# A six-layer transformer forward pass on one core: the order of four pieces of work is changed

## The chip, the cores and the metric

The kernel runs on one core of one Trainium2 chip, alone. The metric is device time in microseconds (us) of one execution. The core has a matrix engine (TensorE, in the profile PE, with its weight loads as PEld), a vector engine (DVE), a scalar engine (ACT), GpSimd (POOL) and SyncE (SP), which here only issues the loads of weights. Each engine runs a program of its own from top to bottom; engines wait for each other through semaphores.

## The reference, cut to what matters

Four layers over 256 rows of 1024 numbers, of the kinds A, B, C and A, and after them two layers of another block, with a final norm. Of the first block:

```python
for i in range(DEPTH):                      # kinds A, B, C, A
    q, k, v, ..., qm = split_cols(x @ w_in, ...)   # kind A has also qi, wi, ki
    q, k = apply_rope(q, cos, sin), apply_rope(k, cos, sin)
    # A: each query attends to the top 64 keys by an indexer's scores
    # B: three dilated groups; C: plain causal attention at this length
    mix = dsa_attention(...) or dilated_attention(...) or moba_attention(...)
    mk, mv = jnp.split(mem_n @ w_mem_kv[i], 2, axis=-1)
    mo = memory_attention(qm, mk, mv)       # 4 heads against 256 memory rows
    mixed = jnp.concatenate([mix, mo], -1) @ w_out[i]
    x = layer_norm(ALPHA * x + mixed, ln1_g[i], ln1_b[i])
    x = layer_norm(ALPHA * x + swiglu(x, w_gate_up[i], w_down[i]), ...)
```

and of the second, two layers of

```python
    mod = c_act @ w_ada + b_ada;  shift, scale, gate = jnp.split(mod, 3, axis=-1)
    h = rms_norm(x, norm_g) * (1.0 + scale) + shift
    rq, rk, rv, rg, sq, sk, sv, sg = split(h @ w_in)
    y_ret = retention(rotary(rq), rotary(rk), rv) * silu(rg)
    # stick-breaking: weights exp(log_beta + suffix sums of log_keep), 8 heads
    y_sb = stick_breaking(sq, sk, sv) * silu(sg)
    x = x + gate * (concatenate([y_ret, y_sb]) @ w_out)
```

All of it is in fp32. (The ";" joins lines, and "..." stands for arguments left out.)

## The kernel before

**Products.** The 256 rows are two row blocks, rb 0 and rb 1, of 128 rows. Every fp32 product is three products of halves: the high half (rounded to the matrix engine's format) and the rest, the low half: L911 is high by high, L912 low weights by high rows, L913 high weights by low rows. Weights come in tiles of 128x2048, loaded by SP into a ring of three raw buffers; ACT rounds a tile to `w_high` (L1234), DVE subtracts to get `w_low` (L1402), and SP issues the next load into a buffer when its low half is done. Five pairs of halves are held. A product leaves its sum in PSUM, and DVE (L1531) or ACT (L1260) copies it out ("evacuates" it); two PSUM buffers are shared by all projections ("gemms"), so a product waits for the evacuation of the one two before it.

**What sets the order.** The class `Plan` writes one list of steps by hand, and every engine's program walks this list and takes its own part of each step. `on` puts the next step of a background generator, and then `split`: the low half of the tile that was rounded last and the rounding of the next. Tiles are halved in the order in which `tile` made them, whatever the order of the products that read them.

**Attention.** In `attention`, after the keys' projection, `some` makes one product of a row block with its evacuation. The product "block" gives the values, "tail" the columns after them: for rb 1 these are memory's queries, which must be turned (transposed by L1051) before the scores (L934). `begin`, called behind the second half of one of the products, takes up the attention units as background. The tiles of the tail are made before those of the values. Behind the first product of layers A stands the background `indexer_work`: rotations of the indexer's parts, its scores, and then eight rounds of a top-8 search (`top8`: L1623 finds eight maxima, L1626 replaces them) for the 64 chosen keys, each a background step; `choose` (L1632, L1634) writes the mask `select_bias`, which the scores read. Rotations of queries and keys (`rope`, L1542 to L1545) are background steps too.

**Hand-over to the second block.** In the last layer's `feed_forward`, `low_aside` gives the low half of one tile (number 229) to GpSimd (L1902). About it stand, on DVE, the norm of rb 0 for the second block (L1739, L1743), whose result PE transposes (L990), then the low half of tile 228, the norm of rb 1 and the low half of tile 230.

**Sticks.** `stick_work` runs four pairs of heads as background: scores (L1177 to L1179), three ACT passes (L1359 to L1363), on DVE the sums to be kept (`sb_keep`: L1799 and two of L1804), then products with a triangular matrix (L1189). `headed` starts the first pair two steps ahead.

**Memory's keys** of layer 0 and the projection of queries share the first 130 us; `proj` says which engine evacuates.

Of the kernel before, what the change touches and what calls it, by code (L numbers as in the profile page):

```python
# [8 lines left out]
F32 = mybir.dt.float32  # L9
# [35 lines left out]
SB_H, SB_D = 8, 64  # L45
# [102 lines left out]
class Plan:  # L148
# [24 lines left out]

    def low(self, count=None, by="low"):

        for _ in range(self.rounded if count is None else count):
            self.add(by)
            self.rounded -= 1

# [203 lines left out]
    def indexer_work(self, layer):  # L383
# [20 lines left out]
        for n in range(TOPK // 8):  # L404
            self.add("top8", (layer, n))
            if n < TOPK // 8 - 1:
                yield
# [49 lines left out]
    def feed_forward(self, layer):  # L457
# [45 lines left out]
        for rb in range(RB):  # L503
# [17 lines left out]
            if rb and layer == LAST:  # L521
                self.low(1)
                self.low(1, "low_aside")
                self.ahead()
            elif rb:
                self.split()
# [22 lines left out]
    def first_layer(self, layer):  # L549
# [10 lines left out]
        def proj(c):  # L560
            by = ("act", "act" if kind == "A" and c < 3 and (layer or c) else "dve")
            return w_in, at, ("proj", c), "half", self.evacuate(("proj", layer, c), by=by)
# [62 lines left out]
    def attention(self, layer, gen, keys, values, tail):  # L625
# [22 lines left out]
        def some(n, tiles, where, sort, hooks):  # L648
            use = self.gemms.take()
            for half in range(2):  # L650
# [3 lines left out]
                hooks[half]()  # L654
        some(0, t, ("proj", layer, 3), "block", [self.on, begin])
        first, second = (0, 1) if kind == "B" else (1, 0)
        some(first, t_tail, ("tail", layer), "tail", [self.on] * 2)
        some(second, t_tail, ("tail", layer), "tail", [self.on] * 2)

# [99 lines left out]
    def stick_work(self, layer):  # L759

        return self.headed([self.stick_breaking(layer, n) for n in range(SB_H // 2)], 2)

    def headed(self, units, steps):

        if steps:
            next(units[0])
            units[0] = self.begun(units[0])
        for _ in range(steps):
            yield
        yield from self.pipelined(units)  # L770

    @staticmethod
    def begun(unit):
        yield
        yield from unit
# [109 lines left out]
    def number(self):  # L885
# [4 lines left out]
        for what, job in self.steps:  # L890
            if what == "high":
                t = next(highs, None)
                if t is not None:
                    steps += [("ada_sum", n) for n in range(done, t)] + [("high", t)]
                    done = t + 1
            elif what in ("low", "low_aside"):
                t = next(lows, None)
                if t is not None:
                    steps.append((what, t))
            else:  # L900
                steps.append((what, job))
        assert done == len(self.tiles) == N_TILES and not self.ada_left and not self.background
        self.steps = steps
        self.aside = [t for what, t in steps if what == "low_aside"]

# [946 lines left out]
def gpsimd_program(pool, K):  # L1852
# [45 lines left out]

    def low_aside(t):
        r, s, w = t % RAW, plan.place[t] % RING, K.width(t)  # L1900
        pool.wait_ge(*K.high.at(t))
        e.tensor_tensor(K.w_lo[:, s, 0:w], K.w_raw[:, r, 0:w], K.w_hi[:, s, 0:w].bitcast(F32),  # L1902
                        ALU.subtract).then_inc(K.taken_aside.hit(t), 1)

    def stats(j):
# [57 lines left out]
    def load_final(_):  # L1963
        pool.wait_ge(*K.modulated.at((DEPTH_2 - 1, 1, 1)))
        e.dma_start(K.shift_row(1), rows(T["final_g_2"])).then_inc(K.ld_final.hit(0, 16), 16)

    pieces = {"load_norm": load_norm, "constants": constants, "low_aside": low_aside, "stats": stats,
              "mem_stats": mem_stats, "ki_stats": ki_stats,
# [26 lines left out]
class Kernel:  # L1995


    def __init__(self, nc, ctx, T, out):
# [138 lines left out]
        self.finished = signal("finished")  # L2137
        self.taken_aside = signal("w_taken_aside")
        self.plan = Plan(self.gemms, self.wide, self.tr)
# [35 lines left out]
    def halved(self, t, whole=False):  # L2175

        if t in self.plan.aside:
            return self.taken_aside.at(t)
        return self.taken.at(t if t or whole else (0, 0))
# [155 lines left out]
```

## Time and profile before

| | |
|---|---|
| median of 3 runs | 1649.32 us (1649.16 to 1650.0) |
| the profiled execution | 1647.88 us |
| its span, from the first to the last instruction | 1646.1 us |
| mean granted clock of TensorE | 0.994 of full speed |
| PE busy | 1592.5 us, 97% |
| DVE busy | 1064.5 us, 65% |
| ACT busy | 722.7 us, 44% |
| POOL busy | 53.6 us, 3% |

PE is busy nearly throughout; 53.6 us of the span it is not, and part of its busy time it ran at a lower clock. So the time of the kernel is PE's products plus the places at which PE waits. Those places are found in the list of PE's waits, and for each of them the timeline of the engine that was waited for tells why it was late.

### The profile page before, as it was taken

How to read it: one execution, taken by the hardware profiler on the slowest of the kernel's cores; microseconds unless marked ns; L12 is line 12 of the kernel's file. 1: busy time of each engine (PE TensorE's matmuls, PEld its weight loads, DVE VectorE, ACT ScalarE, POOL GpSimd, SP SyncE). 2: the span in 40 equal slices, each digit the busy share in tenths (PEclk: the TensorE clock that was granted, in tenths of full speed). 3: DMA queues.
4: the chain of work that ended last, by engine and by line, in shares of the span. 5: the costliest groups of instructions: out<-in, count | busy, mean ns of one | idle time of the engine just before them, and what ended most of it. 6: DMA issues, size and time to landing. Idle time of an engine off the chain costs nothing.

```text
span 1646.1 us, 20172 instructions
## 1 busy us (share of the span) xinstructions
PE 1592.5 (97%) x8388; PEld 1323.8 (80%) x8388; DVE 1064.5 (65%) x1439; ACT 722.7 (44%) x861; POOL 53.6 (3%) x90
## 2 busy tenths in 40 slices
PE   7999999999999999999999999999999989999998
PEld 5898888888878878888888888778888878887976
DVE  5784766647566775575767656847666477556744
ACT  4545444333444433444443443544443334554452
POOL 1100000000000000000000000000100010000000
PEclk9999999999999999999999999999999999999999
DMA  8651466655424766362466644414756536433530
GB/s 267 252 189 69 164 227 235 247 213 179 154 77 166 281 238 247 130 229 78 152 245 233 264 169 164 175 52 151 269 228 250 211 118 228 147 119 124 205 116 26
DMA packets 45035, 299.89 MB, mean 182 GB/s; under 512 B 5444, under 2 KB 5700, under 8 KB 11280
## 3 DMA queue, kind: packets, MB, share of 16 engines
q1 hardware_dynamic: 38736, 278.48, 45.9%
q0 software_dynamic: 5776, 19.01, 3.9%
q8 instruction: 66, 1.08, 0.3%
q10 hardware_dynamic: 432, 1.11, 0.2%
q14 instruction: 25, 0.20, 0.0%
HBM read 296.20 MB, written 2.65 MB: 182 GB/s over the span
## 4 chain that ended last, share of the span: by engine, by line
PE 87%; DVE 9%; issue 2%; DMA 1%; ACT 1%; POOL 0%; SPq 0%; POOLq 0%; DVEq 0%; ACTq 0%
PE psum L911 25%; PE psum L913 25%; PE psum L912 25%; DVE w_low L1402 3%; PE psum L934 3%; PE psum L1125 2%; PE psum L990 2%; PE psum L1137 1%; DMA w_raw<-in_weights 1%; PE psum L1105 1%; PE psum L1051 1%; PE psum L1189 1%; PE psum L1145 1%; DVE arena L1684 1%; DVE work L1743 0%
## 5 line engine op out<-in xcount | busy, mean ns | idle before, releaser
L911 PE MATMUL psum<-w_high,xt_high 128*128 128x512 f32 (+2 forms) x1472 | 576.8, 392 | 16.2 <-DVE w_low L1402 5.0
L1402 DVE TENSOR_TENSOR w_low<-w_raw,w_high 128x2048 fp32r<-128x2048 f32 x240 | 544.9, 2273 | 53.1 <-ACT w_high L1234 52.2
L1234 ACT ACTIVATE w_high<-w_raw 128x2048 fp32r<-128x2048 f32 x241 | 458.8, 1905 | 263.8 <-DMA w_raw<-in_weights 159.4
L913 PE MATMUL psum<-w_high,xt_low 128*128 128x512 f32 (+2 forms) x1472 | 565.8, 384 | 0.0
L912 PE MATMUL psum<-w_low,xt_high 128*128 128x512 f32 (+2 forms) x1472 | 565.0, 384 | 0.0
L911 PEld LDWEIGHTS psum<-w_high,xt_high 128*128 128x128 f32 x1472 | 277.9, 189 | 83.4 <-DVE w_low L1402 10.1
L913 PEld LDWEIGHTS psum<-w_high,xt_low 128*128 128x128 f32 x1472 | 277.9, 189 | 55.8
L912 PEld LDWEIGHTS psum<-w_low,xt_high 128*128 128x128 f32 x1472 | 278.3, 189 | 50.9
L1695 DVE TENSOR_TENSOR arena<-arena,psum 128x256 f32<-128x256 f32 x88 | 37.0, 420 | 216.1 <-ACT arena L1325 215.7
L911 PE MATMUL psum<-w_high,ht_high 128*128 128x512 f32 x352 | 140.9, 400 | 0.0
L913 PE MATMUL psum<-w_high,ht_low 128*128 128x512 f32 x352 | 137.6, 391 | 0.0
L912 PE MATMUL psum<-w_low,ht_high 128*128 128x512 f32 x352 | 137.2, 390 | 0.0
L1325 ACT ACTIVATE arena<-psum 128x256 f32<-128x256 f32 x88 | 33.7, 383 | 231.8 <-PE psum L913 231.8
L1302 ACT ACTIVATE work<-psum,neg_max 128x256 f32<-128x256 f32 (+3 forms) x112 | 49.9, 460 | 72.4 <-DVE neg_max L1651 70.9
L1428 DVE TENSOR_TENSOR xt_low<-psum,xt_high 128x512 fp32r<-128x512 f32 x64 | 42.0, 685 | 55.2 <-ACT xt_high L1242 55.2
L913 PEld LDWEIGHTS psum<-w_high,ht_low 128*128 128x128 f32 x352 | 66.1, 188 | 14.4
L912 PEld LDWEIGHTS psum<-w_low,ht_high 128*128 128x128 f32 x352 | 66.3, 188 | 12.8
L911 PEld LDWEIGHTS psum<-w_high,ht_high 128*128 128x128 f32 x352 | 66.2, 188 | 12.5
L1242 ACT ACTIVATE xt_high<-psum 128x512 fp32r<-128x512 f32 x64 | 36.2, 596 | 79.4 <-PE psum L990 79.0
L1260 ACT ACTIVATE arena<-psum 128x512 f32<-128x512 f32 x48 | 28.6, 595 | 86.2 <-PE psum L913 86.2
L1418 DVE SCALAR_TENSOR_TENSOR arena<-w_raw,c_col,arena 128x512 f32<-128x512 f32 x84 | 63.0, 750 | 2.6
L1897 POOL TENSOR_TENSOR norm_rstd<-norm_rstd,half_neg 128x1 f32<-128x1 f32 (+1 forms) x32 | 19.7, 617 | 1228.9 <-DVE norm_rstd L1472 949.9
(222 smaller groups left out, 1618.0 us busy)
## 6 DMA issues: line engine op xcount, KB each, us to landing
w_raw<-in_weights SPq DMA_DIRECT2D x263, 1024.0 KB, 4.8
norm_params<-in_ln_g POOLq DMA_DIRECT2D x8, 512.0 KB, 4.3
norm_params<-in_ln_b POOLq DMA_DIRECT2D x8, 512.0 KB, 5.8
kv_outside<-arena POOLq DMA_DIRECT2D x3, 512.0 KB, 4.2
mem_kv<-kv_outside POOLq DMA_DIRECT2D x3, 512.0 KB, 3.5
norm_params<-mods_outside POOLq DMA_DIRECT2D x3, 512.0 KB, 5.8
x_rows<-in_x SPq DMA_DIRECT2D x2, 512.0 KB, 9.0
w_raw<-in_weights SPq DMA_DIRECT2D x2, 512.0 KB, 6.4
```

The source lines that it names most:

```text
L911: e.matmul(dst, a_hi, b_hi, start=first, stop=False)
L912: e.matmul(dst, a_hi, b_lo, start=False, stop=False)
L913: return e.matmul(dst, a_lo, b_hi, start=False, stop=last)
L934: m = e.matmul(dst, left, right, start=banks[i] not in banks[:i], stop=banks[i] not in banks[i + 1:])
L1234: e.activation(K.w_hi[:, g % RING, 0:w], K.w_raw[:, r, 0:w], ACT.Copy).then_inc(K.high.hit(t), 1)
L1242: e.activation(hi[:, 4 * j.g:4 * j.g + 4, j.rb * P:j.rb * P + P], psum[:, K.tr.place(j.use), :].rearrange("p (c s) -> p c s", s=P), ACT.Co ...
L1302: m = e.activation(dst, src, ACT.Exp, bias=K.negmax[:, slot, n:n + 1], accum_out=K.expsum[:, slot, n:n + 1])
L1325: e.activation(K.ff_silu[j.step % 2][:, j.rb, :], psum[:, K.gemms.place(j.use), 0:FF_STEP], ACT.Silu).then_inc(K.silu_done.hit((j.layer, j ...
L1402: e.tensor_tensor(K.w_lo[:, s, 0:w], K.w_raw[:, r, 0:w], K.w_hi[:, s, 0:w].bitcast(F32), ALU.subtract).then_inc(K.taken.hit(t), 1)
L1418: m = e.scalar_tensor_tensor(out=acc, in0=w, scalar=c, in1=acc, op0=ALU.mult, op1=ALU.add)
L1428: e.tensor_tensor(lo[at], psum[:, K.tr.place(j.use), :].rearrange("p (c s) -> p c s", s=P), hi[at].bitcast(F32), ALU.subtract).then_inc(K. ...
L1695: e.tensor_tensor(K.ff_h[j.step % 2][:, j.rb, :], K.ff_silu[j.step % 2][:, j.rb, :], bank[:, FF_STEP:BLK], ALU.mult).then_inc(K.gemms.sem( ...
```

## The change

Five pieces of the order are changed; what is computed stays the same.

- In `attention`, for all kinds, memory's queries (tail, rb 1) come first, then the values of rb 0, the tail of rb 0 and, as before, the values of rb 1. Before, the values of rb 0 came first, followed in A and C by tail rb 1 and tail rb 0, in B by tail rb 0 and tail rb 1. `begin` now stands behind the second half of tail rb 1.
- In `indexer_work`, rounds 0 and 1, 2 and 3, 4 and 5 of the top-8 search are one background step each; rounds 6 and 7 stay apart.
- `low_aside` is gone; DVE makes the low half of tile 229 itself, right behind that of 228.
- `stick_work` starts its first pair with `begun_twice`, which puts the DVE sums of pair 0 one background step earlier.
- In layer 0 the projection 0 of rb 1 is evacuated by ACT and no longer by DVE.

```diff
-            if n < TOPK // 8 - 1:
+            if n % 2 if n < 6 else n < TOPK // 8 - 1:
                 yield
...
             if rb and layer == LAST:
-                self.low(1)
-                self.low(1, "low_aside")
+                self.low()
                 self.ahead()
...
-            by = ("act", "act" if kind == "A" and c < 3 and (layer or c) else "dve")
+            by = ("act", "act" if kind == "A" and c < 3 else "dve")
...
-        some(0, t, ("proj", layer, 3), "block", [self.on, begin])
-        first, second = (0, 1) if kind == "B" else (1, 0)
-        some(first, t_tail, ("tail", layer), "tail", [self.on] * 2)
-        some(second, t_tail, ("tail", layer), "tail", [self.on] * 2)
+        some(1, t_tail, ("tail", layer), "tail", [self.on, begin])
+        some(0, t, ("proj", layer, 3), "block", [self.on] * 2)
+        some(0, t_tail, ("tail", layer), "tail", [self.on] * 2)
...
-        return self.headed([self.stick_breaking(layer, n) for n in range(SB_H // 2)], 2)
+        return self.headed([self.stick_breaking(layer, n) for n in range(SB_H // 2)], 2, self.begun_twice)
...
-            units[0] = self.begun(units[0])
+            units[0] = (begun or self.begun)(units[0])
...
+    def begun_twice(unit):
+        next(unit)
+        yield
         yield
         yield from unit
...
-    def low_aside(t):
-        r, s, w = t % RAW, plan.place[t] % RING, K.width(t)
-        pool.wait_ge(*K.high.at(t))
-        e.tensor_tensor(K.w_lo[:, s, 0:w], K.w_raw[:, r, 0:w], K.w_hi[:, s, 0:w].bitcast(F32),
-                        ALU.subtract).then_inc(K.taken_aside.hit(t), 1)
```

From L911 on, the same line stands four further down in the changed kernel (L911 becomes L915, L1402 L1406, L1531 L1535, L1542 L1546, L1623 L1627, L1799 L1803, L1804 L1808).

On DVE in the last layer A, where the search begins, before: a low half, round 1, the rotation of the queries of rb 0 (six rows), and round 2.

```order
L1402 TENSOR_TENSOR w_low<-w_raw,w_high 128x2048
L1623 MAX top<-work 128x8 x2
L1626 MATCH_REPLACE work<-top,work 128x128
L1626 MATCH_REPLACE work<-top,work 128x256
L1542 TENSOR_TENSOR rope_tmp<-arena,rope_cos 128x96
L1542 TENSOR_TENSOR rope_tmp<-arena,rope_sin 128x96
L1542 TENSOR_TENSOR rope_tmp<-arena,rope_cos 128x96
L1542 TENSOR_TENSOR rope_tmp<-arena,rope_sin 128x96
L1544 TENSOR_TENSOR arena<-rope_tmp 128x12x8
L1545 TENSOR_TENSOR arena<-rope_tmp 128x12x8
L1623 MAX top<-work 128x8 x2
```

The same place after, from round 1, which now comes before the low half:

```order
L1627 MAX top<-work 128x8 x2
L1630 MATCH_REPLACE work<-top,work 128x128
L1630 MATCH_REPLACE work<-top,work 128x256
L1406 TENSOR_TENSOR w_low<-w_raw,w_high 128x2048
L1627 MAX top<-work 128x8 x2
L1630 MATCH_REPLACE work<-top,work 128x128
L1630 MATCH_REPLACE work<-top,work 128x256
L1627 MAX top<-work 128x8 x2
L1630 MATCH_REPLACE work<-top,work 128x128
L1630 MATCH_REPLACE work<-top,work 128x256
L1546 TENSOR_TENSOR rope_tmp<-arena,rope_cos 128x96
L1546 TENSOR_TENSOR rope_tmp<-arena,rope_sin 128x96
```

The rotation of the queries of rb 0 stood behind two rounds and one low half; now it stands behind four rounds and one low half.

On DVE at the hand-over to the second block, before: residual sums and statistics of rb 1, one low half (tile 228), the norm of rb 1, one low half (tile 230).

```order
L1487 SCALAR_TENSOR_TENSOR x_rows<-x_rows,psum 128x512
L1494 BN_STATS norm_stats<-x_rows 128x6
L1487 SCALAR_TENSOR_TENSOR x_rows<-x_rows,psum 128x512
L1494 BN_STATS norm_stats<-x_rows 128x6
L1402 TENSOR_TENSOR w_low<-w_raw,w_high 128x2048
L1470 BN_AGGR norm_mean_var<-norm_stats 128x2
L1472 TENSOR_SCALAR norm_rstd<-norm_mean_var 128x1
L1508 SCALAR_TENSOR_TENSOR x_rows<-x_rows,norm_mean_var,norm_params 128x512 x2
L1520 SCALAR_TENSOR_TENSOR x_rows<-x_rows,norm_rstd,norm_params 128x512 x2
L1402 TENSOR_TENSOR w_low<-w_raw,w_high 128x2048
```

After:

```order
L1491 SCALAR_TENSOR_TENSOR x_rows<-x_rows,psum 128x512
L1498 BN_STATS norm_stats<-x_rows 128x6
L1491 SCALAR_TENSOR_TENSOR x_rows<-x_rows,psum 128x512
L1498 BN_STATS norm_stats<-x_rows 128x6
L1406 TENSOR_TENSOR w_low<-w_raw,w_high 128x2048 x2
L1474 BN_AGGR norm_mean_var<-norm_stats 128x2
L1476 TENSOR_SCALAR norm_rstd<-norm_mean_var 128x1
L1512 SCALAR_TENSOR_TENSOR x_rows<-x_rows,norm_mean_var,norm_params 128x512 x2
L1524 SCALAR_TENSOR_TENSOR x_rows<-x_rows,norm_rstd,norm_params 128x512 x2
L1406 TENSOR_TENSOR w_low<-w_raw,w_high 128x2048
```

Ahead of the norm of rb 1 there are two low halves in place of one; GpSimd's program has one instruction less, the subtraction between its reciprocal roots.

On DVE at the first pair of sticks (the same in both layers of the second block), before: low halves, among them a small preparation (L1782), an evacuation and the sums of pair 0.

```order
L1402 TENSOR_TENSOR w_low<-w_raw,w_high 128x2048
L1782 TENSOR_SCALAR norm_rstd<-norm_mean_var 128x4 x2
L1402 TENSOR_TENSOR w_low<-w_raw,w_high 128x2048
L1531 TENSOR_SCALAR arena<-psum 128x512
L1799 SCALAR_TENSOR_TENSOR arena<-psum,arena 128x768
L1804 TENSOR_TENSOR arena<-arena,strict 128x256 x2
L1402 TENSOR_TENSOR w_low<-w_raw,w_high 128x2048
```

After:

```order
L1406 TENSOR_TENSOR w_low<-w_raw,w_high 128x2048
L1786 TENSOR_SCALAR norm_rstd<-norm_mean_var 128x4 x2
L1406 TENSOR_TENSOR w_low<-w_raw,w_high 128x2048
L1803 SCALAR_TENSOR_TENSOR arena<-psum,arena 128x768
L1808 TENSOR_TENSOR arena<-arena,strict 128x256 x2
L1535 TENSOR_SCALAR arena<-psum 128x512
L1406 TENSOR_TENSOR w_low<-w_raw,w_high 128x2048
```

The sums have moved ahead of the evacuation; the low halves stand where they stood.

## Rows read from the trace of the kernel before

**Rows 1.** The list of PE's waits: releaser, us in all, times, longest.
```profile
PE psum L911 <- DVE w_low L1402: 5.0, 5, 1.7
...
PE psum L990 <- DVE work L1743: 4.8, 1, 4.8
...
PE psum L1189 <- DVE arena L1804: 2.6, 2, 1.3
```

**Rows 2.** Timeline (start, duration, operation, idle before and its releaser), 37 to 46 us.
```profile
37.18 0.58 ACT L1260 ACTIVATE arena<-psum 128x512 f32<-128x512 f32 x1
41.88 1.91 ACT L1234 ACTIVATE w_high<-w_raw 128x2048 fp32r<-128x2048 f32 x1 [4.13 <-DMA w_raw<-in_weights]
...
45.04 0.50 PE L911 MATMUL psum<-w_high,xt_high 128*128 128x512 f32 x1 [2.65 <-DVE arena L1531]
```

**Rows 3.** Timeline of DVE and PE in layer 0, 90 to 103 us.
```profile
90.30 2.28 DVE L1402 TENSOR_TENSOR w_low<-w_raw,w_high 128x2048 fp32r<-128x2048 f32 x1
92.50 0.61 DVE L1623 MAX8 top<-work 128x8 f32<-128x128 f32 x2
...
93.79 0.62 DVE L1623 MAX8 top<-work 128x8 f32<-128x128 f32 x2
...
100.03 0.69 DVE L1531 TENSOR_SCALAR arena<-psum 128x512 f32<-128x512 f32 x1 [1.59 <-PE psum L913]
...
102.71 0.28 PE L911 MATMUL psum<-w_high,memt_high 128*128 128x256 f32 x1
```

**Rows 4.** Timeline of PE, first product of the values, layers 0 and 2.
```profile
129.30 0.50 PE L911 MATMUL psum<-w_high,xt_high 128*128 128x512 f32 x1 [0.77 <-DVE w_low L1402]
...
742.31 0.50 PE L911 MATMUL psum<-w_high,xt_high 128*128 128x512 f32 x1 [0.86 <-DVE w_low L1402]
```

**Rows 5.** Timeline of DVE and PE in layer 3, 1051 to 1086 us.
```profile
1051.32 0.62 DVE L1623 MAX8 top<-work 128x8 f32<-128x128 f32 x2
...
1057.35 0.87 PE L1051 MATMUL psum<-ident,arena 128*128 128x128 f32 x6 [1.05 <-DVE arena L1545]
...
1069.89 0.50 PE L911 MATMUL psum<-w_high,xt_high 128*128 128x512 f32 x1 [0.77 <-DVE w_low L1402]
...
1076.42 0.58 PE L934 MATMUL psum<-arena 64*128 64x128 f32 x2 [3.51 <-DVE select_bias L1634]
...
1085.93 0.38 PE L934 MATMUL psum<-arena 64*128 64x128 f32 x2
```

**Rows 6.** Stretches of layer 3: length, busy PE, PEld, DVE, ACT, POOL, clock, DMA.
```profile
1076.40:1081.80 5.40, 5.38 (x33) 5.17 (x34) 1.46 (x3) 1.89 (x4) 0.00 (x0) 0.50 0.17 70
```

**Rows 7.** Timeline of POOL and DVE at the hand-over, 1339 to 1361 us.
```profile
1339.88 4.61 POOL L1902 TENSOR_TENSOR w_low<-w_raw,w_high 128x2048 fp32r<-128x2048 f32 x1 [1.99 <-ACT w_high L1234]
...
1340.17 4.87 DVE L1743 TENSOR_TENSOR work<-work,arena 128x512 f32<-128x512 f32 x1
...
1350.12 2.27 DVE L1402 TENSOR_TENSOR w_low<-w_raw,w_high 128x2048 fp32r<-128x2048 f32 x1
...
1360.61 0.69 DVE L1743 TENSOR_TENSOR work<-work,arena 128x512 f32<-128x512 f32 x1
```

**Rows 8.** Stretches at the hand-over, columns as in Rows 6.
```profile
1345.00:1348.00 3.00, 2.91 (x9) 2.53 (x10) 1.76 (x4) 1.75 (x2) 0.00 (x0) 0.50 0.03 5
...
1364.20:1368.50 4.30, 4.30 (x12) 3.35 (x13) 2.54 (x7) 0.00 (x0) 0.00 (x0) 0.61 1.00 334
```

**Rows 9.** Timeline of DVE and PE at the first sticks, 1427 to 1431 us.
```profile
1427.60 0.69 DVE L1531 TENSOR_SCALAR arena<-psum 128x512 f32<-128x512 f32 x1 [1.70 <-PE psum L913]
1428.21 0.95 DVE L1799 SCALAR_TENSOR_TENSOR arena<-psum,arena 128x768 f32<-128x768 f32 x1
1429.26 0.76 DVE L1804 TENSOR_TENSOR arena<-arena,strict 128x256 f32<-128x256 f32 x2
...
1430.07 0.59 PE L1189 MATMUL psum<-arena,causal 128*128 128x384 f32 x1 [1.32 <-DVE arena L1804]
```

**Rows 10.** Costliest groups of the page: instructions, busy us, mean ns, idle before.
```profile
L1302 ACT ACTIVATE work<-psum,neg_max 128x256 f32<-128x256 f32 (+3 forms) x112 | 49.9, 460 | 72.4 <-DVE neg_max L1651 70.9
```

More of the change, by code:

```diff
@@ L172, in high, with low @@
         self.rounded += 1
[L174 to L178, printed above, removed]
+    def low(self):
+        for _ in range(self.rounded):
+            self.add("low")
+        self.rounded = 0
     def split(self):
@@ L759, in stick_work, with headed @@
     def stick_work(self, layer):
-        return self.headed([self.stick_breaking(layer, n) for n in range(SB_H // 2)], 2)
-    def headed(self, units, steps):
+        return self.headed([self.stick_breaking(layer, n) for n in range(SB_H // 2)], 2, self.begun_twice)
+    def headed(self, units, steps, begun=None):
         if steps:
             next(units[0])
-            units[0] = self.begun(units[0])
+            units[0] = (begun or self.begun)(units[0])
         for _ in range(steps):
@@ L773, in begun @@
     def begun(unit):
+        yield
+        yield from unit
+    @staticmethod
+    def begun_twice(unit):
+        next(unit)
+        yield
         yield
@@ L895, in number @@
                     done = t + 1
-            elif what in ("low", "low_aside"):
+            elif what == "low":
                 t = next(lows, None)
                 if t is not None:
-                    steps.append((what, t))
+                    steps.append(("low", t))
             else:
@@ L903, in number @@
         self.steps = steps
-        self.aside = [t for what, t in steps if what == "low_aside"]
 def products(e, dst, a_hi, a_lo, b_hi, b_lo, first, last):
@@ L1965, in load_final @@
         e.dma_start(K.shift_row(1), rows(T["final_g_2"])).then_inc(K.ld_final.hit(0, 16), 16)
-    pieces = {"load_norm": load_norm, "constants": constants, "low_aside": low_aside, "stats": stats,
+    pieces = {"load_norm": load_norm, "constants": constants, "stats": stats,
               "mem_stats": mem_stats, "ki_stats": ki_stats,
@@ L2137, in __init__ @@
         self.finished = signal("finished")
-        self.taken_aside = signal("w_taken_aside")
         self.plan = Plan(self.gemms, self.wide, self.tr)
@@ L2175, in halved @@
     def halved(self, t, whole=False):
-        if t in self.plan.aside:
-            return self.taken_aside.at(t)
         return self.taken.at(t if t or whole else (0, 0))
```

## The prediction

> **What bounds the kernel now.** I read the list of PE's waits first, because PE is the engine that is nearly always busy, then the timeline at each place where a wait is longer than half a microsecond, then the granted clock in the stretches around the longer pauses. The reader is to see in the list that the changed pieces stand in it: the low halves, the DVE operation L1743 at the hand-over and the sums for sticks (L1804) [rows 1]. PE runs through in between, so what a change gives is what it takes from such a wait, unless another comes in its place. Times below are of the profiled execution (1647.88 us); the median is 1.44 us above it, and I carry the difference over to the median, 1649.32.
>
> **The projection evacuated by ACT.** At 45.04 PE begins a product for which it waited 2.65 us for a DVE evacuation, and that ended there [rows 2]. ACT is rounding a tile from 41.88 to 43.79 (1.91 us), and its own evacuations take 0.58 us [rows 2]. Put behind that rounding, the copy ends at 43.79 + 0.58 = 44.37, so PE starts 45.04 − 44.37 = 0.67 us earlier. The wait does not go away: the rounding, which waited for a load, is late next. DVE's later work moves up by one copy and nobody waits for it. Bounds: 0 and 0.67; I take **0.67**, since everything in the sum has a row.
>
> **The search in pairs, layer 0.** Rounds in a row start 1.29 us apart (92.50 to 93.79), and a low half takes 2.20 from start to start (90.30 to 92.50) [rows 3]. The low halves are overtaken by rounds; none of them is what PE waits for near there. One evacuation is: DVE waited 1.59 us for PE before it began at 100.03, so DVE was free from 98.44 [rows 3]. Four rounds stood ahead of it and now seven do: 98.44 + 3 × 1.29 = 102.31, and with its 0.69 us it ends at 103.0. The product that reuses the bank ran at 102.71 [rows 3]. The change costs 0.29 us; I take **−0.3**, between 0 and −0.5.
>
> **Memory's queries first, layers 0 to 2.** The values' first product waited for the low half of its own tile, 0.77 us in layer 0 and 0.86 in layer 2 [rows 4]; layer 1 has a third such row of 0.86, and layer 3 the fourth, 0.77 [rows 5]. These are four of the five waits, 3.3 of the 5.0 us, that the list puts down to low halves [rows 1]. The tail's tiles are made first and so halved first: a tail product in that place finds its weights ready, and by the time that the values' product comes, one whole product later, their low half is there too. Nothing is added; the products are the same. Gain 0.77 + 0.86 + 0.86 = **2.5**. Below that: if the queries' last rotation holds the tail as well, 0. Above: the first matmul after each pause takes 0.50 us [rows 4], and I allow 0.1 each for the restart, so 2.8.
>
> **Layer 3, both edits together.** Here DVE is busy without a break from the search's first round at 1051.32 until the mask, for which PE waits 3.51 us until 1076.42; in between PE also waits 1.05 us for the queries' rotation and 0.77 for a low half [rows 5]. After the mask, PE runs at half clock (0.50) for 5.40 us [rows 6], which costs 2.7 us of work.
> With the new order DVE has, ahead of the mask, eight rounds (10.3 us), two low halves (4.4) in place of four, and three rotations of some 1.15 us instead of four: the mask is ready near 1071, six us earlier. What is late next is the rotation of the first queries: it now has four rounds and a low half ahead, 1051.32 + 4 × 1.29 + 2.20 = 1058.7, and ends near 1059.9 in place of 1057.35. PE waits there 2.55 us longer, 3.6 in all. From the turn on PE has about 14.3 us of work until the scores; with some 1.6 us of smaller waits for rotations (the last keys' rotation comes behind the mask, near 1072.2) it gets to the scores at 1059.9 + 14.3 + 1.6 = 1075.8. That is 0.6 us before 1076.42, and if the scores then run at full clock, another 2.7 us are saved: 3.3 us at best.
> But the pause has only moved, and a pause of 3.51 us is what the half clock followed here [rows 5, 6]. If the same 5.40 us at half clock come behind the moved pause, their 2.7 us are lost there, of which the 1.6 us of waits absorb their part: loss 1.1, gain 2.2. I take **2.3**, from 1.3 (two low stretches or a late low half) to 3.3. The stretch itself is the evidence for the lower value. The Trainium skill (TensorE: Matmul & The Clock Gate, Part 1) says that the clock's two levels, 1.2 and 2.4 GHz, follow how busy the engine has been recently; by that rule a moved pause takes its slow stretch along (2.2), and without it the gain would be 3.3. The clock of 0.50, which is 1.2 GHz, behind the 3.51 us agrees.
>
> **The low half that GpSimd made.** GpSimd's subtraction runs from 1339.88 to 1344.49. DVE's L1743 began 0.29 us behind it and stood for 4.87 us; the same operation took 0.69 us at 1360.61 [rows 7]. PE waited 4.8 us for it [rows 1], and then ran at half clock for about 3 us [rows 8]. Without GpSimd's operation L1743 takes its 0.69: DVE is 4.18 us earlier. It pays for the second low half with 2.20 us, right behind the first one of 1350.12 [rows 7], ahead of the norm of rb 1 that PE will wait for. Net 1.98. In addition the transposes and products behind the removed pause run at full clock; 3.00 us at 0.50 are 1.5 us of slack [rows 8], and DVE's next operations wait for them. Between 0 and 1.5 I take 0.7, as only the transposes lie in that chain. Together **2.7**. In between PE, being earlier by 4, will wait some 2 us for low halves; the next end is set by DVE's norm. The loads are not later: SP issues them in order of tiles, and the one behind tile 229 had to wait for tile 228 in any case. On top there is a stretch at clock 0.61 after the hand-over, 4.30 us [rows 8], 1.7 us of work; it follows another pause of two microseconds, and I assume that it recurs.
>
> **Sticks.** The triangular product waited 1.32 us for the sums at 1430.07, behind an evacuation at 1427.60 for which DVE had been idle 1.70 us [rows 9]. L1799 and two of L1804 take 1.73 us (1428.21 to about 1429.94). Put before the evacuation, they start in that idle time, at 1425.9, and end by 1427.6, before PE's product does. So no wait remains, and the evacuation is not later than before. Gain 1.3 in each of the two layers, 2.6 by the list [rows 1]; **2.6**, with 0 if the sums' inputs came late; but DVE went from the evacuation into the sums without a pause [rows 9], so their inputs were there.
>
> **The sum.** 0.67 − 0.3 + 2.5 + 2.3 + 2.7 + 2.6 = 10.5 us. 1649.32 − 10.5 = **1638.8 us** (1637.4 for a profiled execution like this one).
>
> **Rivals.**
> First, the bunch of rounds holds the queries' rotation so long that layer 3 gives nothing: the moved pause of 3.6 us, its half clock and the late keys' rotation eat the earlier mask. Its price is 2.3: 1641.1. For it: the pause at the rotation grows as much as the one at the mask shrinks. Against it: the 1.6 us of waits that follow can absorb.
> Second, it wasn't GpSimd that held L1743, and DVE merely gets another low half: then 2.7 turns into −2.2, and the time is 1638.8 + 4.9 = 1643.7. Against it: L1743 ended 0.55 us behind GpSimd's operation, about one ordinary duration [rows 7]. The Trainium skill (SBUF — State Buffer, "SBUF: two separate sides") has a lock for this: of GpSimd and a DVE operation with two inputs in SBUF, the one that starts second stands until the first has ended. By it, L1743 would stand until 1344.49 and then do its work, which is what the row shows, and this rival falls.
> Third, the gains are given back downstream: PE gets earlier to places that DVE or the loads set, and two of the three large terms (2.5, 2.7, 2.6) and the layer-3 term come back as waits there: 10.5 − 7.6 = 2.9, so 1646.4. For it: the hand-over ends on DVE. Against it: PE runs without a pause between these places.
> Fourth, slower: the values of rb 0 are copied by ACT, and they now come one product later, with the attention units already begun. Six exponentials (0.46 us each [rows 10]) and a rounding of 1.91 [rows 2] may then stand ahead of the copy: 4.7 us in each of four layers, 18.7, against the 10.5 gained: 1657.5. It decides only if the first product of probabilities and values is otherwise ready before that copy; but it comes behind the same exponentials and a transposition of their result, so that the copy would have several us left.
>
> **How the numbers follow.** Forecast 0.66, first rival 0.12, second 0.09, third 0.09, fourth 0.04. The measurement can tell about 0.2% from no change, 3.3 us. The forecast and the first two rivals are faster by more (0.87); the third is within (0.09); the fourth slower (0.04). The low end has all upper bounds: 1.0 more in layer 3, 1.7 and 0.8 of clock, 0.3 of restarts, together 3.8: 1635.0. The high end takes in the second rival with 0.8 on top of it: 1644.5. Left out are the third and fourth and a little at the low end, under 2 in 10.
>
> **What would show it.** Right: in the profile after, L1743 at the hand-over takes 0.69 us; no waits for L1804's sums; no wait for a low half at the products behind the last queries; the mask of layer 3 near 1068 (1071 less the 2.9 us of the terms before it), and a wait of 3 to 4 us at the first queries' turn, with a clock of 0.50 behind it. Wrong: L1743 still long; a wait for the values at their first use; a new long wait for low halves behind the search, or a clock that stays at half for longer than the 5.4 us of before.

## The result, and the profile after

The changed kernel takes 1635.58 us (median of 4 runs, 1633.87 to 1636.54) against 1649.66 us (4 runs, 1649.16 to 1651.81) for the kernel before: ratio 0.9911, 95% interval 0.9894 to 0.9928. It is faster by 14.1 us (14.7 by the ratio) where 10.5 were forecast. By the ratio that is 1634.6 us on the median the prediction used, 0.4 us under the low end of its range. On a second occasion it took 1636.51 us (6 runs) beside 1649.81 (11 runs), ratio 0.9922 (0.9907 to 0.9937), 12.9 us by the ratio. The profiled execution after took 1635.26 us, 12.6 less than the 1647.88 of the one before.

Page of the changed kernel, span and busy time:

```profile
span 1633.5 us, 20171 instructions
...
PE 1589.4 (97%) x8388; PEld 1320.9 (81%) x8388; DVE 1061.7 (65%) x1439; ACT 722.5 (44%) x862; POOL 48.9 (3%) x89
```

The list of PE's waits after (us in all, times, longest), which answers to [rows 1]:

```profile
PE psum L915 <- DVE w_low L1406: 4.0, 3, 1.9
PE psum L1055 <- DVE arena L1549: 3.7, 1, 3.7
...
PE psum L915 <- ACT arena L1264: 2.0, 1, 2.0
...
PE psum L994 <- DVE work L1747: 0.7, 1, 0.7
```

L1747 (before: L1743) is down from 4.8 to 0.7 us, the sums for sticks and the mask are gone from the list, the rotation of layer 3 (L1549) has come up from 1.1 to 3.7, and the low halves still stand at 4.0, though none of the three is the values' first product.

Layer 3, timeline of DVE and PE after (answers to [rows 5]):

```profile
1048.14 0.62 DVE L1627 MAX8 top<-work 128x8 f32<-128x128 f32 x2
...
1067.38 0.42 DVE L1638 TENSOR_TENSOR select_bias<-work,causal 128x256 bf16<-128x256 f32 x1
...
1068.69 0.25 DVE L1549 TENSOR_TENSOR arena<-rope_tmp 128x96 f32<-128x96 f32 x1
...
1056.77 0.89 PE L1055 MATMUL psum<-ident,arena 128*128 128x128 f32 x6 [3.65 <-DVE arena L1549]
...
1069.46 0.82 PE L1055 MATMUL psum<-ident,arena 128*128 128x128 f32 x6
...
1073.07 0.94 PE L938 MATMUL psum<-arena 64*128 64x128 f32 x12
```

The pause is where the prediction put it, at the first queries' turn, 3.65 us long. The same piece of the mask in the trace of before:

```profile
1076.51 0.42 DVE L1634 TENSOR_TENSOR select_bias<-work,causal 128x256 bf16<-128x256 f32 x1
```

It is ready at 1067.8, 19.7 us behind the search's first round, and was ready at 1076.9, 25.6 us behind that round (1051.32 [rows 5]). So it comes 5.9 us earlier, where the prediction had six. PE reaches the last keys' turn at 1069.46, half a microsecond behind their rotation, without a wait, and the scores at 1073.07 wait for nothing.

Granted clock after, in two stretches (length, busy PE, PEld, DVE, ACT, POOL, clock, DMA), layer 3 and hand-over, which answer to [rows 6, 8]:

```profile
1056.77:1061.00 4.23, 4.23 (x15) 3.46 (x16) 3.94 (x21) 0.87 (x2) 0.00 (x0) 0.60 0.06 23
...
1355.70:1360.00 4.30, 4.28 (x21) 3.59 (x22) 2.58 (x7) 0.83 (x2) 0.00 (x0) 1.00 0.98 341
```

The slow clock of layer 3 has moved along with the pause (0.60 over the first 4.2 us behind it, and 1.00 from 1061 on). At the hand-over, where [rows 8] had 0.61, it is 1.00.

The hand-over on DVE after (answers to [rows 7]):

```profile
1334.15 0.69 DVE L1747 TENSOR_TENSOR work<-work,arena 128x512 f32<-128x512 f32 x1
...
1339.47 4.48 DVE L1406 TENSOR_TENSOR w_low<-w_raw,w_high 128x2048 fp32r<-128x2048 f32 x2
```

0.69 us in place of 4.87, and two low halves in a row. The first sticks after, DVE and PE (answers to [rows 9]):

```profile
1415.77 0.95 DVE L1803 SCALAR_TENSOR_TENSOR arena<-psum,arena 128x768 f32<-128x768 f32 x1
1416.82 0.76 DVE L1808 TENSOR_TENSOR arena<-arena,strict 128x256 f32<-128x256 f32 x2
1417.56 0.69 DVE L1535 TENSOR_SCALAR arena<-psum 128x512 f32<-128x512 f32 x1
...
1418.64 0.91 PE L1193 MATMUL psum<-arena,causal 128*128 128x384 f32 x2
```

The sums are done before the evacuation begins, and L1193 starts without a wait. At the start, PE's product at 45 us now waits for ACT, 2.00 us in place of 2.65 [rows 2]:

```profile
45.19 0.50 PE L915 MATMUL psum<-w_high,xt_high 128*128 128x512 f32 x1 [2.00 <-ACT arena L1264]
```

**Where the 12.6 us went.** All traces have the same 8388 matmuls on PE, and outside the edited places in the same order. So one can take a matmul by its number and compare its start in two traces; the growth of the difference over a stretch is what that stretch gained or lost. These are my own differences, in us against the trace of before (negative is faster), for all traces of this study. The stretches are named by times of before.

| | start, to 100 | search of layer 0, 100 to 116 | values, layers 0, 1, 2 | 455 to 520 | layer 3, 1045 to 1092 | hand-over, 1330 to 1375 | sticks, both | end |
|---|---|---|---|---|---|---|---|---|
| after | +0.15 | +0.38 | −1.06, −1.29, −1.18 | −0.04 | −2.84 | −4.04 | −1.38, −1.31 | −12.62 |
| after_again | +1.15 | +0.39 | −1.06, −1.15, −1.23 | +1.50 | −3.03 | −3.89 | −1.38, −1.31 | −10.57 |
| e_order | −1.44 | +0.39 | +0.03, −0.13, −0.01 | −0.06 | −1.52 | −2.44 | −1.38, −1.31 | −7.94 |
| e_rounds | +0.61 | −0.00 | −1.06, −1.26, −1.17 | −0.03 | +0.47 | −2.44 | −1.38, −1.31 | −7.68 |
| e_pool | +0.78 | +0.38 | −1.06, −1.38, −1.15 | −0.07 | −1.99 | −1.58 | −1.38, −1.31 | −8.76 |
| e_both | −0.18 | +0.38 | −1.06, −1.14, −1.19 | −0.01 | −2.84 | +2.20 | −1.38, −1.31 | −6.77 |
| e_sticks | +0.47 | +0.38 | −1.06, −1.24, −1.17 | −0.07 | −2.83 | −4.02 | −0.00, −0.01 | −9.40 |
| e_act | +1.02 | +0.38 | −1.06, −1.07, −1.20 | −0.07 | −2.87 | −4.01 | −1.38, −1.31 | −11.08 |
| v_rounds | −0.98 | +0.00 | −1.06, −1.22, −1.30 | +0.01 | −1.84 | −3.87 | −1.38, −1.31 | −12.83 |
| w_first | −0.74 | −0.00 | −1.06, −1.15, −1.17 | +1.57 | −1.71 | −4.04 | −1.38, −1.31 | −11.04 |
| w_mixed | +2.34 | −0.00 | −1.06, −1.19, −1.17 | −0.05 | −3.19 | −2.45 | −1.38, −1.31 | −9.45 |

Between these stretches nothing moves by more than 0.4 us. There is one trace of each kernel.

### The profile page after: what moved, and what is told of

Read it like the earlier page. It is cut to its first block, busy times and chain, and to the rows that moved or that the text cites. A ratio compares the mean times of both kernels' runs of the same rounds, so it can differ in the third digit from the quotient of the medians.

```text
span 1633.5 us, 20171 instructions
## 1 busy us (share of the span) xinstructions
PE 1589.4 (97%) x8388; PEld 1320.9 (81%) x8388; DVE 1061.7 (65%) x1439; ACT 722.5 (44%) x862; POOL 48.9 (3%) x89
## 3 DMA queue, kind: packets, MB, share of 16 engines
HBM read 296.20 MB, written 2.65 MB: 183 GB/s over the span
## 4 chain that ended last, share of the span: by engine, by line
PE 88%; DVE 8%; issue 2%; DMA 1%; ACT 1%; POOL 0%; SPq 0%; POOLq 0%; DVEq 0%; ACTq 0%
PE psum L915 25%; PE psum L917 25%; PE psum L916 25%; PE psum L938 3%; DVE w_low L1406 3%; PE psum L1129 2%; PE psum L994 2%; DMA w_raw<-in_weights 1%; PE psum L1141 1%; PE psum L1055 1%; PE psum L1109 1%; PE psum L1149 1%; PE psum L1193 1%; DVE arena L1688 1%; DVE work L1630 0%
## 5 line engine op out<-in xcount | busy, mean ns | idle before, releaser
L915 PE MATMUL psum<-w_high,xt_high 128*128 128x512 f32 (+2 forms) x1472 | 576.7, 392 | 14.9 <-DVE xt_low L1432 4.4
L1406 DVE TENSOR_TENSOR w_low<-w_raw,w_high 128x2048 fp32r<-128x2048 f32 x241 | 546.8, 2272 | 53.4 <-ACT w_high L1238 52.6
L915 PEld LDWEIGHTS psum<-w_high,xt_high 128*128 128x128 f32 x1472 | 278.0, 189 | 81.8 <-DVE w_low L1406 8.8
L915 PE MATMUL psum<-w_high,ht_high 128*128 128x512 f32 x352 | 140.9, 400 | 0.0
L915 PEld LDWEIGHTS psum<-w_high,ht_high 128*128 128x128 f32 x352 | 66.2, 188 | 12.5
L1655 DVE TENSOR_REDUCE neg_max<-psum 128x4 f32<-128x1024 f32 (+3 forms) x31 | 32.6, 1052 | 38.9 <-PE psum L938 38.9
```

What stands on the lines that cost most here:

```text
L915: e.matmul(dst, a_hi, b_hi, start=first, stop=False)
```

## The experiments

Times vary from run to run by some 4 us either way (before: 1644.54 to 1651.24 in 9 runs), so for single edits the table says more than the medians; both are given. The median of before was 1648.64 us (9 runs) beside the first four kernels, 1649.91 (11) beside the next three, and 1649.81 (11) beside the last three.

**The order of products undone** (e_order).

```diff
-        some(1, t_tail, ("tail", layer), "tail", [self.on, begin])
-        some(0, t, ("proj", layer, 3), "block", [self.on] * 2)
-        some(0, t_tail, ("tail", layer), "tail", [self.on] * 2)
+        some(0, t, ("proj", layer, 3), "block", [self.on, begin])
+        first, second = (0, 1) if kind == "B" else (1, 0)
+        some(first, t_tail, ("tail", layer), "tail", [self.on] * 2)
+        some(second, t_tail, ("tail", layer), "tail", [self.on] * 2)
```

> Changed kernel with the old order of products in attention, all else as after. Theory 1 (each edit gives back the wait that stood at its place): the values' first product waits 0.8 to 0.9 us for a low half again in layers 0 to 2, 1.05 to 1.3 us each with its restart, 3.5 us together, and up to 0.9 in layer 3: 1639.1 to 1640.0 against 1635.6. Theory 2 (the order gave little by itself and the rest is the clock): the waits come back, but by less than 2 us in all: under 1637.6.

Measured: 1641.66 us (1639.72 to 1643.7), ratio to before 0.9954 (0.9941 to 0.9966). Timeline of PE, the values' first product in layers 0 and 3:

```profile
128.24 0.50 PE L916 MATMUL psum<-w_high,xt_high 128*128 128x512 f32 x1 [0.77 <-DVE w_low L1407]
...
1073.07 0.50 PE L916 MATMUL psum<-w_high,xt_high 128*128 128x512 f32 x1 [1.06 <-DVE w_low L1407]
```

The waits are back. In layers 0 to 2 the whole gain of 3.5 us goes with them (+0.03, −0.13, −0.01 in the table), and layer 3 keeps 1.52 of 2.84. Theory 1 holds by its places. The time is a miss: the median is 1.7 us above the 1639.1 to 1640.0 expected. The profiled execution (1639.96 us) is within, but it is the second fastest of the five.

**The rounds one by one** (e_rounds).

```diff
-            if n % 2 if n < 6 else n < TOPK // 8 - 1:
+            if n < TOPK // 8 - 1:
```

> Changed kernel with the eight rounds of the search one step each again. Theory 1 (the pairs give layer 3 its gain): the mask is late again, PE waits about 3.5 us for it and runs at half clock behind it; layer 3 loses 2.8 us, layer 0 wins 0.3 back: 1638.1. Theory 2 (the new order of products alone gives layer 3 its gain): 1635.3, and no wait for the mask above 1 us.

Measured: 1639.42 us (1637.7 to 1640.79), ratio 0.994 (0.9928 to 0.9953). PE at the scores of layer 3, and the clock before and behind:

```profile
1073.89 1.44 PE L938 MATMUL psum<-arena 64*128 64x128 f32 x10 [4.89 <-DVE select_bias L1638]
```

```profile
1068.70:1073.70 5.00, 0.30 (x3) 0.09 (x1) 4.90 (x17) 0.00 (x0) 0.00 (x0) 0.89 0.97 342
1073.70:1076.00 2.30, 2.11 (x18) 1.92 (x19) 0.67 (x3) 0.00 (x0) 0.00 (x0) 0.50 0.26 107
1076.00:1079.50 3.50, 3.50 (x11) 2.83 (x10) 0.96 (x1) 2.11 (x6) 0.00 (x0) 0.51 0.00 0
```

Theory 1 holds, with a larger loss than the 2.8 us expected for layer 3 (3.3, from −2.84 to +0.47) and a median 1.3 us above the 1638.1. More than that, the new order without the pairs is worth +0.47 in layer 3, a loss: PE is sooner through with its products, finds the mask no earlier, and the pause is 4.89 us and no longer 3.51. With the pairs and without the order it is −1.52, with both −2.84. By these traces, one of each kind, the two edits need each other there.

**GpSimd's low half back** (e_pool).

```diff
-                self.low()
+                self.low(1)
+                self.low(1, "low_aside")
```

with the function and the signal that belong to it, as before.

> Changed kernel in which GpSimd again makes the low half of tile 229. Theory 1 (lock between the two engines, and what follows the hand-over depends on it): L1747's second instruction takes 4.9 us again, PE pauses 4.8 us, and the slow clock after the hand-over returns too: 2.4 + 1.5 = 3.9 us, 1639.5. Theory 2 (the clock after the hand-over was chance): only 2.4 us, 1638.0, with full clock there.

Measured: 1638.84 us (1636.11 to 1639.86), ratio 0.9935 (0.9923 to 0.9948). GpSimd and DVE:

```profile
1335.37 4.62 POOL L1908 TENSOR_TENSOR w_low<-w_raw,w_high 128x2048 fp32r<-128x2048 f32 x1 [1.98 <-ACT w_high L1240]
...
1335.68 4.87 DVE L1749 TENSOR_TENSOR work<-work,arena 128x512 f32<-128x512 f32 x1
```

and the clock behind the hand-over:

```profile
1360.00:1364.00 4.00, 4.00 (x21) 3.34 (x20) 2.24 (x7) 0.86 (x2) 0.00 (x0) 1.00 1.00 337
```

Theory 2 holds. The stall is back and costs 2.46 us (−1.58 against −4.04), but the clock behind the hand-over stays full. With the same code there as before, this trace is 1.58 us faster than that of before: that much of the 4.04 was the clock, and no work of the edit.

**Both engines make the low half** (e_both). GpSimd's subtraction stands at its old place, and DVE repeats it when GpSimd is done; PE and the loads wait for DVE's alone. (Cut here: the function and the signal that belong to it.)

```diff
+                self.add("low_aside")
                 self.low()
...
+        if t in plan.aside:
+            v.wait_ge(*K.taken_aside.at(t))
```

> Changed kernel in which GpSimd makes the low half of tile 229 as before and DVE makes it again behind it, so that PE and the loads wait for DVE alone. Theory 1 (the two engines exclude each other): the norm's product on DVE that starts inside GpSimd's operation stands until that ends, 4.9 us in place of 0.69, though nothing it needs comes from GpSimd; DVE and the end of the hand-over are 4.2 us later, 4 to 6.5 us in all with the clock: 1639.6 to 1642.1. Theory 2 (it was a wait for data or semaphores): 0.69 us, and 1635.6.

Measured: 1641.88 us (1640.49 to 1643.33), ratio 0.9958 (0.9944 to 0.9972).

```profile
1333.59 4.62 POOL L1912 TENSOR_TENSOR w_low<-w_raw,w_high 128x2048 fp32r<-128x2048 f32 x1 [1.98 <-ACT w_high L1242]
...
1333.90 4.87 DVE L1753 TENSOR_TENSOR work<-work,arena 128x512 f32<-128x512 f32 x1
...
1338.69 0.68 DVE L1438 TENSOR_TENSOR xt_low<-psum,xt_high 128x512 fp32r<-128x512 f32 x1
```

L1753 needs nothing from GpSimd, which works on other buffers, and it stands 4.87 us again: it ends at 1338.77, 0.56 us behind GpSimd's operation (1333.59 + 4.62 = 1338.21), about its usual 0.69. So it is the engine that was held, not a wait for data; the operation just ahead (L1749, 1333.11) had begun before GpSimd's and took its usual 0.75. The Trainium skill (SBUF — State Buffer, "SBUF: two separate sides") describes such a lock, in which the one that starts second stands for the whole of the other; these rows agree. The hand-over is 6.24 us later than after (+2.20 against −4.04): 4.2 of that is the stall on DVE; the other 2 I put down to the clock, which was slow behind the stall and again behind the last pause (1.6 us of it: e_order, e_rounds and w_mixed, with the code of after there and a slow clock behind that pause, have −2.44 or −2.45 in place of −4.04).

**Sticks' sums behind the evacuation** (e_sticks).

```diff
-        return self.headed([self.stick_breaking(layer, n) for n in range(SB_H // 2)], 2, self.begun_twice)
+        return self.headed([self.stick_breaking(layer, n) for n in range(SB_H // 2)], 2)
```

> Changed kernel with the first sums for sticks behind the evacuation again, in both layers. Theory 1 (DVE's idle time ahead of the evacuation paid for the sums): PE waits 1.3 us for L1808 at each first triangular product again, 1.4 to 1.5 with the restart: 2.6 to 2.9 us, 1638.2 to 1638.5. Theory 2 (the evacuation's place matters as much): nothing, 1635.6.

Measured: 1638.52 us (1636.9 to 1640.83), ratio 0.9938 (0.9926 to 0.9949).

```profile
1420.65 0.59 PE L1193 MATMUL psum<-arena,causal 128*128 128x384 f32 x1 [1.32 <-DVE arena L1808]
```

The wait is the old one to the hundredth, and the table has 0.00 in both layers in place of −1.38 and −1.31. Theory 1 holds in size and time.

**The first projection evacuated by DVE** (e_act).

```diff
-            by = ("act", "act" if kind == "A" and c < 3 else "dve")
+            by = ("act", "act" if kind == "A" and c < 3 and (layer or c) else "dve")
```

> Changed kernel with the first projection's second row block evacuated by DVE again. Theory 1: the pause at 43 us grows from 2.2 to 2.8 us: 1636.2, which is at the edge of what the comparison can tell. Theory 2 (the start of the kernel is set by the loads): 1635.6.

Measured: 1637.82 us (1636.52 to 1639.06), ratio 0.9929 (0.9917 to 0.9941). From its list of PE's waits:

```profile
PE psum L915 <- DVE arena L1535: 2.7, 1, 2.7
```

The wait is 2.7 again and not 2.0. Between matmuls at 24 and 44.9 us of before, e_act moves by 0.00 and seven of the other ten traces by −0.58 to −0.73 (the remaining three, after, after_again and w_mixed, have a slow clock near 25 us); the edit is worth the 0.64 of that. The median can't show so little.

**Other steps of the search** (v_rounds): 0; 1; 2 and 3; 4 and 5; 6 and 7.

```diff
-            if n % 2 if n < 6 else n < TOPK // 8 - 1:
+            if n < 2 or n in (3, 5):
```

> Changed kernel with the search's steps grouped 0; 1; 2 and 3; 4 and 5; 6 and 7, as many steps as after, but the first two apart. Theory 1 (the pause at the first queries' turn is the two rounds ahead of the rotation): that pause falls from 3.65 to about 1.05 us, no half clock follows, and PE next waits for the last keys' rotation, which is no earlier: the scores start 0.5 us earlier; layer 0 wins 0.3 back: 1634.8. Theory 2 (the half clock behind the pause was what cost the time, the keys' rotation is in time): 1.9 us for the clock and 0.3: 1633.4.

Measured: 1634.9 us (1634.2 to 1639.34), ratio 0.9917 (0.9905 to 0.9929), not to be told from the changed kernel's. PE at the last keys' turn of layer 3, and the clock there:

```profile
1067.68 1.51 PE L1055 MATMUL psum<-ident,arena 128*128 128x128 f32 x6 [3.22 <-DVE arena L1549]
```

```profile
1064.20:1067.70 3.50, 0.28 (x4) 0.10 (x2) 3.36 (x16) 0.00 (x0) 0.00 (x0) 0.93 0.03 12
1067.70:1070.70 3.00, 3.00 (x15) 3.00 (x16) 3.00 (x2) 0.87 (x2) 0.00 (x0) 0.51 0.00 0
```

A miss for both theories. The pause at the first queries fell to 1.05 us, and as theory 1 had it, PE next waited for the last keys' rotation; but that wait is 3.22 us long and has the slow clock behind it, where no other wait can take it up. Layer 3 gives 1.84 in place of 2.84, where theory 1 had 0.5 more. Layer 0 got its 0.38 back. That the median meets theory 1's 1634.8 is luck: this trace has 1.1 us less than that of after at the start, which the edit does not touch.

**The changed kernel again** (after_again), with no edit.

> The changed kernel itself, unaltered, on another occasion. Theory 1 (the edits give 11.7 us by their places; the rest of the 14.1 was which pauses the slow clock happened to follow): between 11 and 13 us below before in the median, and in its trace another set of pauses followed by half clock than in the first trace. Theory 2 (14.1 is what the change gives): 13.5 us or more, and the same stretches at half clock.

Measured as told with the result: 1636.51 us (1635.32 to 1638.61). Between the two theories, nearer to the first by the ratio (12.9 us) and a little above it by the medians (13.3). Its trace is 2.0 us longer than the first one, and the table says where: 1.0 us at the start, 1.5 between 455 and 520. The 1.0 is there by 23 us, ahead of the slow clock that both traces have near 25 us, and its cause stays open. At the other place it is the clock:

```profile
480.00:485.00 5.00, 3.08 (x19) 2.24 (x18) 4.97 (x10) 2.89 (x4) 0.00 (x0) 1.00 0.26 41
485.00:488.50 3.50, 3.50 (x11) 2.67 (x10) 0.38 (x2) 1.83 (x8) 0.00 (x0) 0.53 0.57 241
```

The first trace has, at the same instructions, the same pause and a full clock:

```profile
479.00:484.00 5.00, 3.09 (x19) 2.22 (x16) 4.96 (x9) 2.99 (x4) 0.00 (x0) 1.00 0.28 61
484.00:488.00 4.00, 3.24 (x20) 2.61 (x19) 1.25 (x4) 2.28 (x9) 0.00 (x0) 1.00 0.44 186
```

**Single rounds in layer 0 only** (w_first).

```diff
-            if n % 2 if n < 6 else n < TOPK // 8 - 1:
+            if (n % 2 or not layer) if n < 6 else n < TOPK // 8 - 1:
```

> Changed kernel with single rounds in layer 0 and pairs in layer 3 only. Theory 1 (the pairs cost layer 0 0.38 us by a late evacuation and give it nothing): that pause of 0.29 us is gone, all other stages as in the changed kernel, 0.4 us less. Theory 2 (the early low halves they delay matter elsewhere): a new wait for a low half in the first 200 us.

Measured: 1636.18 us (1635.49 to 1636.84), ratio 0.992 (0.9905 to 0.9934). The pause is gone and the stretch gains 0.38, with no new wait behind it: theory 1. In the time it is not seen.

**Three rounds ahead of the rotation** (w_mixed): single rounds in layer 0, and in layer 3 the steps 0; 1 and 2; 3 and 4; 5 and 6; 7.

```diff
-            if n % 2 if n < 6 else n < TOPK // 8 - 1:
+            if n in (0, 2, 4, 6) or not layer and n < TOPK // 8 - 1:
```

> Changed kernel with single rounds in layer 0, and in layer 3 the steps 0; 1 and 2; 3 and 4; 5 and 6; 7. Theory 1 (the first queries' rotation waits for the rounds ahead of it): three rounds stand there instead of four, the pause is 2.4 us and not 3.65, PE waits 0.4 to 0.9 us for the last keys' rotation later, and layer 3 gives 0.4 to 0.8 us more than the 2.8 of the changed kernel; with layer 0, 0.8 to 1.2 us less than the changed kernel. Theory 2 (a pause moved towards the scores costs more, as its half clock finds no wait to hide in): layer 3 gives less than 2.8.

Measured: 1635.29 us (1634.66 to 1638.43), ratio 0.992 (0.9904 to 0.9935). PE at the first queries' and the last keys' turn:

```profile
1057.48 0.90 PE L1055 MATMUL psum<-ident,arena 128*128 128x128 f32 x3 [2.35 <-DVE arena L1549]
...
1071.10 0.63 PE L1055 MATMUL psum<-ident,arena 128*128 128x128 f32 x4 [0.90 <-DVE arena L1549]
```

Both pauses have the lengths that theory 1 gave them, and layer 3 gives 3.19, the most of all, with 0.38 in layer 0. That is 0.35 more than after in layer 3 and 0.16 more than after_again, where 0.4 to 0.8 was expected. It is the order I would keep by the table, 0.5 to 0.7 us better than the change; the medians on one chip, 1635.29 and 1636.51, point the same way, but their intervals overlap, so it isn't shown by time.

## Why the prediction was right or wrong

The direction and the mechanism of each edit were right; the forecast gain was 10.5 us, and 12.6 (trace) to 14.1 (median) came, just past the low end of the range. Two steps failed: the size of the term for the order in layers 0 to 2, and the assumption that the slow clock behind the hand-over recurs. Term by term, from the table:

- **Evacuation by ACT**: 0.67 forecast, 0.64 measured (e_act). The next wait is for ACT, as told.
- **Pairs in layer 0**: −0.3 forecast, −0.38 measured. The evacuation began at 102.41 after and PE's product at 103.15; without pairs (e_rounds, w_first) nothing is lost. One correction: the price was paid for no gain in that layer.
- **Order, layers 0 to 2**: 2.5 forecast, 3.5 measured (1.06 + 1.29 + 1.18). This is a mis-sized term. The step that failed took the idle time in the row (0.77 and 0.86) for what the pause costs and put the restart at no more than 0.1 each, on top of the range only. It is the one term that went clearly past its own bound (2.8, by 0.7). By the table, each pause cost 0.2 to 0.5 us more than its idle time; e_order gives all of it back. In layer 0 the rows of before show where the time is:

```profile
127.71 0.82 PE L1051 MATMUL psum<-ident,arena 128*128 128x128 f32 x6
129.30 0.50 PE L911 MATMUL psum<-w_high,xt_high 128*128 128x512 f32 x1 [0.77 <-DVE w_low L1402]
129.63 0.39 PE L912 MATMUL psum<-w_low,xt_high 128*128 128x512 f32 x1
129.86 0.39 PE L913 MATMUL psum<-w_high,xt_low 128*128 128x512 f32 x1
```

The six transposes start 0.11 us apart and last 0.27 each (5 × 0.11 + 0.27 = 0.82), so that matmuls in a row overlap. The idle time counts from the end of the last one and leaves out 0.16 us of lost overlap. The second matmul behind the pause then starts 0.33 us behind the first, and the third 0.23 behind the second: 0.10 more. 0.77 + 0.16 + 0.10 = 1.03, of 1.06 measured.

- **Layer 3**: 2.3 forecast, 2.84 measured, 1.7 to 3.0 in seven traces with the same code there, inside the 1.3 to 3.3 given. The pause moved, its slow clock came along, shorter than the 5.40 us that the forecast allowed (0.60 over 4.23 us), and the waits for the rotations took most of that up, as the lower branch of the forecast had it. PE enters this stretch 3.18 us earlier than before and reaches the scores 3.35 us earlier (1073.07 against 1076.42), so that only 0.2 of the 2.84 is an earlier start of the scores: the rest is the half clock behind the mask, which is gone. The two smallest gains of the seven, 1.71 (w_first) and 1.99 (e_pool), are in the traces with the longest slow stretch behind the moved pause (in w_first the clock is 0.53 from 1056 to 1063.2). That the two edits are worth −1.52 and +0.47 alone was not foreseen.
- **GpSimd's low half**: 2.7 forecast, of which 1.98 is the net of the two engines' work and 0.7 the clock behind the removed pause; 2.46 measured (e_pool), which leaves 0.48 for that clock. The second rival, that DVE was held by something else, is refuted by e_both.
- **The clock behind the hand-over**: the prediction said of this stretch, "it follows another pause of two microseconds, and I assume that it recurs". That assumption failed: in the trace after it did not recur, worth 1.6 us (e_pool, at the same old code, was 1.58 us faster than before without it). It did recur in e_order, e_rounds, e_both and w_mixed. It should have been an even chance and not an assumption; only the low end of the range had it.
- **Sticks**: 2.6 forecast, 2.69 measured.

So the edits (five, and not four as the title says) are worth 0.64 − 0.38 + 3.53 + 2.84 + 2.46 + 2.69 = 11.8 us by their places, 1.3 over the forecast, of which the order is 1.0 and layer 3 0.5. In the trace of after the clock behind the hand-over adds 1.6, and the start, with its slow clock near 25 us, takes 0.8 away (+0.15 in place of −0.64): 12.6. That closes the sum for the trace. For the medians (14.1 and 13.3 us; by the ratios 14.7 and 12.9) I put the rest down to the slow clock too, which is argued only, since the unprofiled runs have no clock by stretch. Their mean clocks point the same way: 0.9931 on average over 31 runs of before and 0.9952 over ten of the changed kernel. Among runs of one kernel 0.001 more clock goes with some 1.1 us less time, so by this estimate some 2.3 us of the difference go with the clock, the edits' own share of it included. The profiled execution of before, 1647.88 us, was 1.8 us faster than the first median, so a sum made against it had that much less to find.

The first rival did not come: layer 3 gave its 2.84. Nor did the third and fourth: nothing downstream gave back more than 0.4 us, and no trace shows a wait for the values' copy.

## What to carry to other kernels

On an engine that is nearly always busy, a pause can cost more than the idle time in its row (here 1.06 to 1.29 us for 0.77 and 0.86): the lost overlap and the restart belong to it. When a wait goes, follow what is next late on the same two engines before taking the whole of it, and ask at which place a pause that can't be removed does the least harm: in layer 3, in front of other waits, most of its slow clock was taken up (2.84 us gained), and with the pause right before the scores the gain was 1.0 less (1.84, v_rounds). Two edits in one stage can be worth more together than apart, so price the pair on the new order, not each alone on the old one.

## What the runs showed of the hardware that was not expected

The same pause in the same code is followed by half clock in some executions and not in others. Behind the pause of 1.9 to 2.7 us near 43 us the clock fell in 5 of 12 traces (e_rounds, e_pool, e_sticks, e_act, w_mixed: 1.6 us each), behind that of 1.9 us near 482 in 2 of 12 (after_again, w_first: 1.5 and 1.6 us), behind the last one of the hand-over in 5 of the 9 in which it is 2.17 us long (in the other three it is 1.1 to 1.4); behind the 3.65 us at the first queries' turn of layer 3 in all eight traces that have it. A fall that no later wait takes up, of 1.5 to 1.6 us, is more than twice what the edit at the start is worth (0.64), and such falls are part of what the runs of one kernel differ by: 1.5 of the 2.0 us between the two traces of the changed kernel.

And a GpSimd operation of 4.62 us made a DVE operation of 0.69 us last 4.87 us, in three traces and with no data between them, so that moving 2.2 us of work off DVE had cost it 4.2.
